# One-hot rows of the expert weights interleaved by two tokens in place of four

### Which function is being tuned?

```python
v1, i1 = lax.top_k(sc[..., 0, :], 16)          # sc: scores against 2 x 128 sub-keys, per head
v2, i2 = lax.top_k(sc[..., 1, :], 16)
cand = v1[..., :, None] + v2[..., None, :]
cand_idx = i1[..., :, None] * 128 + i2[..., None, :]
top_s, pos = lax.top_k(cand.reshape(..., 256), 16)
idx = take_along_axis(cand_idx, pos)            # 8 heads x 16 = 128 experts per token
g = softmax(top_s)
act = gelu(einsum('td,tkd->tk', h, expert_u[idx]))
out = einsum('tk,tkd->td', g * act, expert_v[idx])
```

### What does the change do?

Within a one-hot tile, tokens were interleaved by four: element (j, i, t) of a tile [4, 128, 4] holds row entry i of token 4j + t, so the 128 entries of one token lie 8 bytes apart. After the change the tile is [8, 128, 2], and the entries of a token lie 4 bytes apart. The tiles keep their 2048 elements, the operations and matmuls keep their number and sizes, and the constant iota tile shrinks from 512 to 256 columns. The innermost run of the three VectorE operations goes from four elements to two.

```diff
-            ohj = HI.take_n("ohj", [128, 4, 128, 4], BF16, 2)
-            rig = HI.take_n("rig", [128, 4, 128, 4], BF16, 2)
+            ohj = HI.take_n("ohj", [128, 8, 128, 2], BF16, 2)
+            rig = HI.take_n("rig", [128, 8, 128, 2], BF16, 2)
...
-            iota4 = HI.take("iota4", [128, 128, 4], BF16)
+            iota2 = HI.take("iota2", [128, 128, 2], BF16)
...
                                 for t in range(4):
-                                    m = pe.matmul(p[:, t * 128:(t + 1) * 128], lhsT=ohj[k % 2][:, j, :, t], rhs=rig[k % 2][:, j, :, t],
+                                    m = pe.matmul(p[:, t * 128:(t + 1) * 128], lhsT=ohj[k % 2][:, 2 * j + t // 2, :, t % 2], rhs=rig[k % 2][:, 2 * j + t // 2, :, t % 2],
                                                   start=True, stop=True)
...
-                        iv = iota4[:].unsqueeze(1).to_broadcast([128, 4, 128, 4])
+                        iv = iota2[:].unsqueeze(1).to_broadcast([128, 8, 128, 2])
 
                         def col(w):
-                            return sl[:, w, 16 * k:16 * k + 16].rearrange("p (q t) -> p q t", q=4).unsqueeze(2).to_broadcast([128, 4, 128, 4])
+                            return sl[:, w, 16 * k:16 * k + 16].rearrange("p (q t) -> p q t", q=8).unsqueeze(2).to_broadcast([128, 8, 128, 2])
```

More of the change, by code:

```diff
@@ L92, in build @@
     ident_d = dt_in("ident", [128, 128])
-    iota4_d = dt_in("iota4", [128, 512])
+    iota2_d = dt_in("iota2", [128, 256])
     iota16_d = dt_in("iota16", [128, 256])
@@ L1426, in pool_f @@
                     pool.dma_start(out=iota16[:], in_=iota16_d.rearrange("p (a b) -> p a b", a=16)).then_inc(S["io_in"], 16)
-                    pool.dma_start(out=iota4[:], in_=iota4_d.rearrange("p (a b) -> p a b", a=128)).then_inc(S["io_in"], 16)
+                    pool.dma_start(out=iota2[:], in_=iota2_d.rearrange("p (a b) -> p a b", a=128)).then_inc(S["io_in"], 16)
                     for s in range(NS):
@@ L2079, in prep_shared @@
         "ident": np.eye(128, dtype=f),
-        "iota4": g(np.broadcast_to(np.repeat(iota, 4)[None, :], (128, 512))),
+        "iota2": g(np.broadcast_to(np.repeat(iota, 2)[None, :], (128, 256))),
         "iota16": g(np.broadcast_to(np.repeat(iota[0:16], 16)[None, :], (128, 256))),
```

### What does the profiler show before the change?

How to read it: one execution, slowest core, us unless ns; L and a number is a source line. 1 busy time by engine, 2 the same in 40 slices (tenths; PEclk the granted TensorE clock), 3 DMA queues, 4 the chain that set the end, 5 groups by cost and what they waited for, 6 DMA issues and landing times.

```text
span 3469.4 us, 52614 instructions; the slowest of 8 cores (3441.7 to 3469.4 us)
## 1 busy us (share of the span) xinstructions
PE 2992.4 (86%) x15304; PEld 1494.8 (43%) x15560; DVE 2247.0 (65%) x6277; ACT 1357.6 (39%) x2294; POOL 128.9 (4%) x252
## 2 busy tenths in 40 slices
PE   5775987887765466998999999999999999999999
PEld 2332433443432243443565444466444456444444
DVE  3776555664489884776885577887477788433333
ACT  4664664553643353222343322244322244321112
POOL 0000000001000000000000000000000000000000
PEclk9987996887987656999999999999999999999999
DMA  6571625598366677896866654466754466665553
GB/s 121 82 120 25 83 40 118 124 143 153 87 134 134 113 189 217 202 210 181 233 231 207 224 176 155 163 219 211 244 184 162 153 204 223 213 230 197 190 188 128
DMA packets 171717, 573.23 MB, mean 165 GB/s; under 512 B 11824, under 2 KB 77360, under 8 KB 163120
## 3 DMA queue, kind: packets, MB, share of 16 engines
q1 hardware_dynamic: 149792, 377.75, 34.0%
q0 software_dynamic: 21648, 192.10, 27.4%
HBM read 579.45 MB, written 162.53 MB: 214 GB/s over the span
## 4 chain that ended last, share of the span: by engine, by line
PE 66%; DVE 14%; DMA 8%; issue 7%; ACT 5%; DVEq 1%; SPq 0%; ACTq 0%; POOL 0%; POOLq 0%
PE ps_pO L157 22%; PE ps_pA L157 21%; PE ps_pX L1499 6%; PE ps_ppr L157 3%; PE ps_pX L157 3%; DMA sb_ut<-ub 2%; PE ps_bpX L157 2%; PE ps_opr L157 2%; DVE sb_eq L1853 1%; PE ps_cpS L157 1%; DVE sb_eq L1850 1%; DMA sb_wsl<-wd_d 1%; DVE sb_eq L1846 1%; DMA sb_bxt<-xown 1%; DMA wd_d<-sb_Wst 1%
## 5 line engine op out<-in xcount | busy, mean ns | idle before, releaser
L157 PE MATMUL ps_pA<-sb_hf,sb_ut 128*128 128x512 bf16 x4096 | 977.7, 382 | 21.6 <-DMA sb_ut<-ub 10.9
L157 PE MATMUL ps_pO<-sb_vt,sb_gw 128*128 128x512 bf16 x3922 | 951.0, 381 | 41.9 <-DVE sb_acc L1918 16.5
L1649 ACT ACTIVATE sb_ge<-ps_pA 128x512 bf16<-128x512 f32 x512 | 305.6, 597 | 1228.6 <-PE ps_pA L157 1152.7
L157 PEld LDWEIGHTS ps_pO<-sb_vt,sb_gw 128*128 128x128 bf16 x4096 | 403.6, 99 | 498.4 <-issue 46.1
L157 PEld LDWEIGHTS ps_pA<-sb_hf,sb_ut 128*128 128x128 bf16 x4096 | 405.6, 99 | 491.4 <-issue 37.1
L1918 DVE TENSOR_TENSOR sb_acc<-ps_pO,sb_acc 128x512 f32<-128x512 f32 x512 | 353.3, 690 | 335.9 <-PE ps_pO L157 310.2
L1942 DVE TENSOR_TENSOR sb_gw<-sb_ge,sb_wsl 128x512 bf16<-128x512 bf16 (+2 forms) x512 | 214.4, 419 | 343.7 <-ACT sb_ge L1649 308.9
L1640 ACT ACTIVATE sb_Wst<-ps_pX 128x512 bf16<-128x512 f32 x512 | 277.8, 596 | 208.2 <-PE ps_pX L1499 199.9
L1499 PE MATMUL ps_pX<-sb_rig,sb_ohj 128*128 128x128 bf16 x2048 | 283.0, 295 | 52.5 <-ACT sb_Wst L1640 32.5
L1499 PEld LDWEIGHTS ps_pX<-sb_rig,sb_ohj 128*128 128x128 bf16 x2048 | 226.2, 117 | 116.1 <-issue 67.5
L1882 DVE TENSOR_TENSOR sb_rig<-sb_iota,sb_sl 128x2048 bf16<-128x2048 bf16 x128 | 156.4, 1222 | 19.2 <-PE ps_pX L1499 17.5
(11 more groups left out here) (263 smaller groups left out, 3275.8 us busy)
## 6 DMA issues: line engine op xcount, KB each, us to landing
sb_ut<-ub SPq DMA_DIRECT2D x256, 512.0 KB, 4.7
sb_vt<-vb SPq DMA_DIRECT2D x64, 2048.0 KB, 9.8
wd_d<-sb_Wst POOLq DMA_DIRECT2D x32, 2048.0 KB, 8.7
sb_wsl<-wd_d SPq DMA_DIRECT2D x62, 1024.0 KB, 8.7
ub<-uT POOLq DMA_DIRECT2D x64, 512.0 KB, 9.3
vb<-ev POOLq DMA_DIRECT2D x64, 512.0 KB, 9.6
sb_xTp<-xTp POOLq DMA_DIRECT2D x6, 2048.0 KB, 17.4
sb_bxt<-xown SPq DMA_DIRECT2D x16, 512.0 KB, 7.3
```

The costliest lines, as they stand in the source:

```text
L157: m = pe.matmul(out_ap, lhsT=l, rhs=r, start=(i == 0), stop=(i == n - 1))
L1649: act.activation(out=ge[n % 2][:], in_=pA[n % 3][:], func=AF.Gelu_apprx_tanh).then_inc(S["ge"], 1)
```

### How long did it take before?

| what | value |
|---|---|
| time, three runs | 3467.36, 3588.33, 3778.08 us |
| profiled execution: time, span | 3471.28 us, 3469.4 us |
| spans of the 8 cores | 3441.7 to 3469.4 us |
| PE busy | 2992.4 us, 86% |
| DVE busy | 2247.0 us, 65% |
| ACT busy | 1357.6 us, 39% |
| chain that ended last | PE 66%, DVE 14%, DMA 8%, issue 7%, ACT 5% |

### Faster or slower?

The edit saved 2.4% of the run time.

The changed kernel took 3394.91 us, median of 10 runs (lowest 3378.14), against 3476.73 us, median of 10, for the kernel before. The ratio is 0.9762, 95% interval 0.9735 to 0.979: 2.4% faster, about 83 us (0.0238 x 3471).

The account below looks back on a forecast made before the run. TensorE was taken to bound the weight-building dense slots, then VectorE: 5.35 less 4.5 to 4.6 us over 96 slots gives 72 to 82 us, the first group 0 to 8. Taking 72 from 3467 us gave 3395 us, range 3370 to 3480.

Parts of the forecast that it names:

- TensorE was the limit where weights are built beside dense slots: Dense slots that build weights: TensorE busy 86.5 of 87 us at full clock, VectorE 71.3 us.
- The slot of 5.35 us: Dense slot building weights, before the change: about 5.35 us of TensorE against 4.35 us of VectorE.
- a small matmul cost some 61 ns for its spread-out columns: Small matmuls on one-hot tiles: 8-byte distance costs some 61 ns each, 94 us at most over 1536; 4 bytes nearly full rate.
- VectorE would keep its pace: VectorE's three operations on the one-hot tiles: stay at 1224 ns, two elements at a time, with runs of two.
- the way to a slower kernel that the prediction named: Runs of two halve VectorE's pace: operations grow about 1.05 us, slots 7.5 us, total 3770 us; chance of slower 0.12.
- VectorE would then bound the slot at 4.5 to 4.6 us: Dense slots building weights, after the change: VectorE bounds them at 4.5 to 4.6 us, TensorE needing about 4.4 us.
- 72 to 82 were forecast: Dense part: 5.35 less 4.5 to 4.6 us a slot, over 96 slots, saves 72 to 82 us.
- the first group's 32 steps would give 0 to 8 us: First token group's 32 steps: held by VectorE, busy 76.8 of 87 us, so they give 0 to 8 us.

### Why was the prediction right, and where it was off?

The main cause, shown: TensorE's read of the moving operand. With a token's 128 entries 8 bytes apart, a small matmul followed the one before after 115 ns; with 4 bytes, after 57 ns. There are 1536 of them in slots where TensorE is never idle, so 1536 x 58 ns = 89 us came off the path. The dense part became 89 us shorter in the mean of cores 4 to 7, and the kernel about 83 us faster (ratio 0.9762 to the kernel before). With only the moving one-hot tile put back to four tokens the ratio was 0.9994, interval 0.998 to 1.0008, so the gain was gone. With only the stationary one put back, two runs took 3374.52 and 3376.45 us, beside 3378.14 us for the fastest run of the changed kernel, so it stayed.

- That TensorE was the limit where weights are built beside dense slots (86.5 of 87 us busy): right. The slot of 5.35 us that it set out from comes from that window's 518 weight loads; its 510 matmul records would give 5.43 us, and the starts in the timeline give 5.3.
- That a small matmul cost some 61 ns for its spread-out columns, read off against contiguous ones in the same trace (115 against 54 ns): right; 58 ns came back. A version that reads 128 adjacent elements, and so computes other weights than the tokens', started them 56 ns apart, so a distance of 4 bytes costs at most 1 ns.
- That VectorE would keep its pace: right. The three operations stayed at 1.22 to 1.24 us. With one token per run, where the repeated operand has a step of 0, they took 2.28 us and the kernel 3758.08 us, so the way to a slower kernel that the prediction named, VectorE at half its pace, is real, but begins at runs of one. The Trainium skill, "VectorE: DVE Perf Modes", "What auto-detection actually checks", states that two 16-bit elements are taken at a time if every tensor has step 1 or -1; these two durations agree.
- That VectorE would then bound the slot at 4.5 to 4.6 us: wrong, and the term of the sum that was mis-sized. Slots measured 4.37 us. The prediction had VectorE's work right, 4.35 us a slot, and TensorE's nearly so, 4.4 us, but set the slot 0.15 to 0.25 us above VectorE's work with no row to show what for. No such waits came: in 50 us of the stage (1770 to 1820 us, core 4 after) both engines were busy for all 50.00.

```profile
core 4: us, PE busy (x) PEld busy (x) DVE busy (x) ACT busy (x) POOL busy (x), PEclk, DMA share, GB/s
1770.00:1820.00 50.00, 50.00 (x369) 28.36 (x368) 50.00 (x59) 30.23 (x58) 1.60 (x3) 1.00 0.79 284
```

Which of the two holds the slot can't be read from such a row. The run with VectorE's multiply cut to an eighth settles it: VectorE fell to 67.5 of 87 us and the slot stayed at 4.37 us. TensorE alone holds it, so its whole saving of 89 us arrived in the dense part, where 72 to 82 were forecast.

- That the first group's 32 steps would give 0 to 8 us, since VectorE holds them: the size was right, at its lower end (the dense part starts at 1342.3 us before and 1342.2 after on core 4, and 4 us later in the mean of cores 4 to 7), the reason only half. In that stage the granted clock is near half speed (1.2 GHz, the lower level), where the read of spread-out columns hardly holds TensorE up: in 1285 to 1325 us, at 0.50 before and 0.54 after, the small matmuls' record is 293 ns before and 297 after. With VectorE's multiply cut to an eighth, that stage ended 17 us sooner, where the cut took 0.93 us off each of 32 steps, 30 us, so VectorE holds it in part.
- That 3395 us met the median of 3394.91 us is luck. The prediction took 72 us from 3467; between the two medians, 3476.73 and 3394.91 us, lie 82 us. A start 10 us too low and a saving 10 us too small cancelled. The forecast ratio was 0.979, the measured 0.9762.

### What carries over to other kernels?

Read what strided operands cost TensorE by setting a matmul's record and its distance to the next one beside those of a contiguous matmul of the same shape in the same trace; the moving operand is the one to look at. A layout that two engines share has an optimum between them: here VectorE needs pairs of neighbours and TensorE wants at most 4 bytes between bf16 columns, and a run of two serves both. A run of one made the kernel 290 us slower than the kernel before, a run of eight some 175 us, each in a single run of the program. Where two engines are level in a stage, don't add slack for waits by guess: shorten the work of one and see whether the slot moves.

### What did the runs show of the hardware?

The moving read costs next to nothing extra at 4 bytes between bf16 columns (57 ns a matmul of 128 columns, 56 when contiguous), and from there to 16 bytes the time is in proportion: 115 ns at 8 bytes, 230 ns at 16, which is 0.9 and 1.8 ns a column. Whether it goes on growing beyond 16 bytes no run here tells. The Trainium skill, "SBUF — State Buffer", "Door 1: The DMA port swizzle", says that SBUF has lines of 16 bytes and that two hits to a line suffice for full bandwidth. For TensorE's moving operand this case measures otherwise: at 8 bytes, two hits to a line, it runs at half the rate, and only at 4 bytes, four hits, at the full one.

This cost is one of time, not of TensorE's cycles. The small matmuls' groups in 1285 to 1325 us, where the granted clock was 0.50 to 0.54, for entries 8 bytes apart (before, core 4), 4 bytes (after, core 4) and 16 bytes (interleaved by eight):

```profile
L1499 PE MATMUL ps_pX<-sb_rig,sb_ohj 128*128 128x128 bf16 x160 | 22.2, 293 | 16.8 <-ACT sb_Wst L1640 14.5 <-DVE sb_rig L1885 2.4
```

```profile
L1499 PE MATMUL ps_pX<-sb_rig,sb_ohj 128*128 128x128 bf16 x176 | 22.7, 297 | 16.7 <-ACT sb_Wst L1640 13.5 <-DVE sb_rig L1885 3.1
```

```profile
L1499 PE MATMUL ps_pX<-sb_rig,sb_ohj 128*128 128x128 bf16 x151 | 37.6, 412 | 2.4 <-ACT sb_Wst L1640 1.4 <-DVE sb_rig L1885 1.0
```

At full clock the three records were 295, 218 and 410 ns: only the one of 4 bytes moved with the clock. From one small matmul to the next it took 117 ns at 8 bytes ((8 x 138.8 - 293)/7), 105 ns at 4 bytes ((8 x 129.0 - 297)/7) and 226 ns at 16 ((8 x 249.0 - 412)/7). So near half clock 8 bytes cost 12 ns over 4 bytes, where at full clock they cost 58, and 16 bytes hurt at either.

The load of the stationary operand was 113 to 116 ns at 8 bytes and 97 at 4. With it alone at 8 bytes the matmuls started 60 ns apart in place of 57, so it was all but hidden behind them. Why it read 112 ns at 4 bytes when only the moving operand was put back was not tried.
